# Token halves at the border of a gated convolution and an MLP, and two weight units of a conformer layer prepared early

### What does this kernel compute?

```python
# first block (DiT-like): gated convolution, then squared-ReLU MLP, both with pre- and postnorm
h_lat = h_lat + mod_lat[2] * rmsnorm(y_lat, g_post)            # y_lat: output of short_gated_conv
f_lat = squared_relu_mlp(modulate(rmsnorm(h_lat, g_pre_ff), mod_lat[3], mod_lat[4]), mlp_w_in[i], mlp_w_out[i])
...
# second block, layer 1 (after the even mixer and the FFN of layer 0)
def conformer_conv(h, w_pw1, dw_w, dw_b, ln_g, ln_b, w_pw2):
    a, g = jnp.split(h @ w_pw1, 2, axis=-1)
    u = a * jax.nn.sigmoid(g)
    u = causal_dwconv(u, dw_w, dw_b)                           # 31 taps
    u = jax.nn.silu(layer_norm(u, ln_g, ln_b))
    return u @ w_pw2
```

### What does the change do?

At the first border the work is cut into token halves of 256. TensorE multiplies units 14 and 15 for the first half of the tokens, then for the second, and so the first two MLP units; the sums with ones, both roots, the update of X and the modulation are done for one half and then for the other. The modulation columns (`mod_columns`) come after units 12 and 13, and the four fillers go. The gating of Y stays on VectorE. Semaphores that are done with are used again for the steps of the first half. At the conformer's border the weights of units U_PW1 and U_PW1 + 1 get buffers of their own (WHX, WLX), are loaded and split within the FFN ahead, and the loads and splits of the later units keep their places or move up by one.

```diff
+        RAWX = at("RAWX", 172.625, [P, 8, UW])
+        WHX = [at("WHX_0", 128, [P, 8, UW], F32R), at("WHX_1", 148.5, [P, 8, UW], F32R)]
+        WLX = [at("WLX_0", 136, [P, 8, UW], F32R), at("WLX_1", 156.5, [P, 8, UW], F32R)]
...
+            def first_conf_unit(n):
+                if n == 0:
+                    sp.wait_ge(s_mm, U_EOUT + 4)
+                else:
+                    sp.wait_ge(s_fl, 3)
+                for h in range(2):
+                    sp.dma_start(RAWX[:, :, h * P:h * P + P], pw1[:, :, h, n * P:n * P + P]).then_inc(s_fw, 16)
...
+                    if layer == 0 and first < 8:
+                        first_conf_unit(first // 4)
...
+            add_front(4)
+            add_front(5)
+            add_back(4)
+            add_back(5)
...
+            def shift_half(c, half):
+                t, y, h = (t_t, t_y, t_h) if half == 0 else (sp_t, sp_y, sp_h)
+                n_t, n_y = (T_T, T_Y) if half == 0 else (8, 8)
+                act.wait_ge(t, n_t + c + 1)
+                act.activation(TF[:, c % 2, tokens(half)], TA[:, c % 2, tokens(half)], ACT.Identity, scale=sc_(S_GS1 + c),
+                               bias=sc_(S_MOD + 24 + c)).then_inc(y, 1)
+                act.wait_ge(y, n_y + c + 1)
+                act.activation(XH[:, c, tokens(half)], TF[:, c % 2, tokens(half)], ACT.Copy).then_inc(h, 1)
...
+            for n in (4, 6):
+                square_half(n, 0)
+                square_half(n + 1, 0)
+                gate_half(n, 0)
+                gate_half(n + 1, 0)
+            first_rms(0)
+            second_rms(0)
+            hi_half(U_MLP, 0, 0)
+            square_half(4, 1)
+            square_half(5, 1)
+            hi_half(U_MLP, 0, 1)
+            act.wait_ge(s_sm, 19)
+            shift_half(0, 0)
+            gate_half(4, 1)
+            gate_half(5, 1)
+            shift_half(1, 0)
+            square_half(6, 1)
+            square_half(7, 1)
+            gate_half(6, 1)
+            gate_half(7, 1)
             hi_half(U_MLP + 1, 1, 0)
-            rms(ST_Y0, 1.0 / D, S1_BANK)
+            shift_half(2, 0)
             hi_half(U_MLP + 1, 1, 1)
-            act.wait_ge(s_ss, ST_X1 + 1)
-            act.activation(SQ[:, :], TF[:, 0, :], ACT.Ln, scale=1.0 / D).then_inc(s_ln, 1)
-            act.wait_ge(s_ln, ST_X1 + 1)
-            act.activation(SQ[:, :], SQ[:, :], ACT.Exp, scale=-0.5).then_inc(s_r, 1)
-            act.wait_ge(s_sm, 19)
-            split_shift(1, S_GS1, S_MOD + 24)
+            shift_half(3, 0)
+            first_rms(1)
+            shift_half(4, 0)
+            shift_half(5, 0)
+            second_rms(1)
+            shift_half(6, 0)
+            shift_half(7, 0)
+            for c in range(DC):
+                shift_half(c, 1)
...
+                            act.wait_ge(s_fw, 48 + 32 * n)
+                            for k in (slice(0, 4), slice(4, 8)):
+                                act.activation(WHX[n][:, k, :], RAWX[:, k, :], ACT.Copy).then_inc(s_fh, 1)
...
-            hi_half(U_PW1, 0, 0)
             square(ST_X3, 4, X[:, 4, :])
             square(ST_X3, 5, X[:, 5, :])
-            hi_half(U_PW1, 0, 1)
             square_half_pair(0)
             half_rms(0)
             split_half_pair(0, 0)
             half_rms(1)
             split_half_pair(0, 3)
             split_half_pair(1, 0)
-            hi_half(U_PW1 + 1, 1, 0)
+            early_hi(2, 0)
             split_half_pair(1, 1)
-            hi_half(U_PW1 + 1, 1, 1)
...
+            def evict_half(u, half):
+                n0, j = 2 * (u - 12), u % 2
+                if half == 0:
+                    dve.wait_ge(t_mm, T_MM + u - 13)
+                else:
+                    dve.wait_ge(s_mm, u + 1)
+                for c in range(2):
+                    dve.tensor_copy(Y[:, n0 + c, tokens(half)], PS_[:, 2 * j + c, tokens(half)]
+                                    ).then_inc(*((t_ev, 1) if half == 0 else (s_xu, 1)))
+                if half == 0:
+                    dve.wait_ge(t_ev, T_EV + n0 - 2)
+                else:
+                    dve.wait_ge(s_xu, 8 * ST_Y0 + n0 + 2)
+                    dve.tensor_copy(sc_(S_DUMP), sc_(S_EPS)).then_inc(s_ev, 1)
+                for n in (n0, n0 + 1):
+                    dve.wait_ge(*((x_sp, n - 2) if half or n < 6 else (t_xsp, T_XSP + n - 5)))
+                    stt(cross_half(n, half), Y[:, n, tokens(half)], sc_(S_2MG0 + n), X[:, n, tokens(half)], ALU.mult, ALU.mult
+                        ).then_inc(*((t_xp, 1) if half == 0 else (x_p, 1)))
...
+            def second_sum(half):
+                v, r, (step, n) = TF[:, 0, tokens(half)], R[:, tokens(half)], ((t_v, T_V), (x_v, 0))[half]
+                if half == 0:
+                    dve.wait_ge(t_r, T_R + 1)
+                    dve.wait_ge(t_x23, T_X23 + 2)
+                else:
+                    dve.wait_ge(s_r, ST_Y0 + 1)
+                    dve.wait_ge(x_23, 2)
+                tt(v, PS_[:, S2_BANK, 0:TH], r, ALU.mult).then_inc(step, 1)
+                dve.wait_ge(step, n + 1)
+                tt(v, PS_[:, COL_BANK, TH:T], v, ALU.add).then_inc(step, 1)
+                dve.wait_ge(step, n + 2)
+                tt(v, v, r, ALU.mult).then_inc(step, 1)
+                dve.wait_ge(step, n + 3)
+                dve.wait_ge(s_ms, 2)
+                stt(v, PS_[:, S0_BANK, tokens(half)], float(D), v, ALU.mult, ALU.add
+                    ).then_inc(*((t_ss, 1) if half == 0 else (s_ss, 1)))
+            def gated(c, half):
+                y = Y[:, c, tokens(half)]
+                tt(y, y, R[:, tokens(half)], ALU.mult).then_inc(*((t_pn, 1) if half == 0 else (s_pn, 1)))
+            def updated(c, half):
+                dve.wait_ge(*((t_pn, T_PN + c + 1) if half == 0 else (s_pn, c + 1)))
+                stt(X[:, c, tokens(half)], Y[:, c, tokens(half)], sc_(S_MG0 + c), X[:, c, tokens(half)], ALU.mult, ALU.add
+                    ).then_inc(*((t_xu, 1) if half == 0 else (s_xu, 1)))
+            def scaled(c, half):
+                if c == 0:
+                    dve.wait_ge(*((t_r, T_R + 2) if half == 0 else (s_r, ST_X1 + 1)))
+                dve.wait_ge(*((t_xu, T_XU + c + 1) if half == 0 else (s_xu, 8 * ST_X1 + c + 1)))
+                tt(TA[:, c % 2, tokens(half)], X[:, c, tokens(half)], SQ[:, tokens(half)], ALU.mult
+                   ).then_inc(*((t_t, 1) if half == 0 else (sp_t, 1)))
+            def next_chunk(c, half):
+                dve.wait_ge(*((t_h, T_H + c + 1) if half == 0 else (sp_h, 8 + c + 1)))
+                tt(XL[:, c, tokens(half)], TF[:, c % 2, tokens(half)], XH[:, c, tokens(half)].bitcast(F32), ALU.subtract
+                   ).then_inc(*((t_x, 1) if half == 0 else (s_x, 1)))
+                if c + 2 < DC:
+                    updated(c + 2, half)
+                    if c + 3 < DC:
+                        gated(c + 3, half)
+                    scaled(c + 2, half)
+            evict_half(14, 0)
+            add_half_square(4, 0)
+            add_half_square(5, 0)
+            evict_half(15, 0)
+            add_last_pairs(0)
+            second_sum(0)
+            gated(0, 0)
+            gated(1, 0)
+            gated(2, 0)
+            evict_half(14, 1)
+            updated(0, 0)
+            updated(1, 0)
+            scaled(0, 0)
+            scaled(1, 0)
+            lo_half(U_MLP, 0, 0)
+            next_chunk(0, 0)
+            lo_half(U_MLP, 0, 1)
+            add_half_square(4, 1)
+            add_half_square(5, 1)
+            next_chunk(1, 0)
+            evict_half(15, 1)
+            next_chunk(2, 0)
+            add_last_pairs(1)
+            lo_half(U_MLP + 1, 1, 0)
+            next_chunk(3, 0)
+            lo_half(U_MLP + 1, 1, 1)
+            next_chunk(4, 0)
+            second_sum(1)
+            next_chunk(5, 0)
+            next_chunk(6, 0)
+            gated(0, 1)
+            gated(1, 1)
+            gated(2, 1)
+            updated(0, 1)
+            updated(1, 1)
+            scaled(0, 1)
+            scaled(1, 1)
+            next_chunk(7, 0)
             for c in range(DC):
-                dve.wait_ge(sp_h, 8 + c + 1)
-                tt(XL[:, c, :], TF[:, c % 2, :], XH[:, c, :].bitcast(F32), ALU.subtract).then_inc(s_x, 1)
-                if c == 0:
-                    gated(2)
-                if c + 2 < DC:
-                    updated(c + 2)
-                if c + 3 < DC:
-                    gated(c + 3)
-                if c + 2 < DC:
-                    scaled(c + 2)
-                if c == 2:
-                    lo_half(U_MLP + 1, 1, 1)
+                next_chunk(c, 1)
...
+                            for half, k in enumerate((slice(0, 4), slice(4, 8))):
+                                dve.wait_ge(s_fh, 2 * n + half + 2)
+                                tt(WLX[n][:, k, :], RAWX[:, k, :], WHX[n][:, k, :].bitcast(F32), ALU.subtract
+                                   ).then_inc(s_fl, 1)
...
-            lo_half(U_PW1, 0, 0)
+            dve.wait_ge(s_lo, halves(U_PW1, 0))
```

(162 more changed lines are left out.)

138 lines of the change are left out of this document (86 added, 52 removed).

### What does the profiler show before the change?

The page is one execution under the profiler, slowest core; times in us unless marked ns, Lnnn a source line. Parts: engine busy times, 40 slices in busy tenths (PEclk is TensorE's granted clock), DMA queues, the critical chain, the costliest instruction groups (busy, mean ns, idle before and its releaser), DMA issues.

```text
span 1704.0 us, 21691 instructions
## 1 busy us (share of the span) xinstructions
PE 1684.6 (99%) x7761; PEld 1378.0 (81%) x7761; DVE 1095.3 (64%) x1674; ACT 692.0 (41%) x992; POOL 162.1 (10%) x160
## 2 busy tenths in 40 slices
PE   8999999999999999999999999999999999999999
PEld 7888878888888788888888888887756888888888
DVE  6799885353535586755653663679998666366374
ACT  4322362232323336644432432457666443243243
POOL 1000400000000042100000000005881000000000
PEclk9999999999999999999999999999999999999999
DMA  8676413323333133403233322232211333323222
GB/s 282 222 238 218 130 57 124 99 99 99 117 99 99 50 99 100 126 26 99 98 99 99 98 99 98 79 94 77 73 50 50 99 98 99 99 98 99 78 83 87
DMA packets 184994, 180.46 MB, mean 106 GB/s; under 512 B 3888, under 2 KB 182324, under 8 KB 184924
## 3 DMA queue, kind: packets, MB, share of 16 engines
q1 hardware_dynamic: 184924, 179.54, 33.3%
HBM read 173.15 MB, written 2.10 MB: 103 GB/s over the span
## 4 chain that ended last, share of the span: by engine, by line
PE 88%; DVE 7%; issue 2%; ACT 1%; POOL 1%; DVEq 0%; POOLq 0%; DMA 0%; SPq 0%; ACTq 0%
PE PSUM L1806 23%; PE PSUM L1808 23%; PE PSUM L1807 23%; DVE PSUM L1738 3%; POOL CP L620 1%; DVE WL L1119 1%; PE PSUM L2187 1%; PE PSUM L2219 1%; PE PSUM L2220 1%; PE PSUM L2218 1%; PE PSUM L1838 1%; PE PSUM L1896 1%; PE PSUM L1840 1%; PE PSUM L1839 1%; PE PSUM L2251 1%
## 5 line engine op out<-in xcount | busy, mean ns | idle before, releaser
L660 ACT ACTIVATE WH<-RAW 128x1024 fp32r<-128x1024 f32 x274 | 281.7, 1052 | 719.5 <-PE PSUM L1808 681.2
L1806 PE MATMUL PSUM<-XH,WH 128*128 128x512 f32 x1152 | 449.9, 391 | 0.0
L1808 PE MATMUL PSUM<-XH,WL 128*128 128x512 f32 x1152 | 448.7, 389 | 0.0
L1807 PE MATMUL PSUM<-XL,WH 128*128 128x512 f32 x1152 | 448.7, 389 | 0.0
L1119 DVE TENSOR_TENSOR WL<-RAW,WH 128x1024 fp32r<-128x1024 f32 x274 | 336.4, 1250 | 7.9 <-ACT WH L660 7.7
L1806 PEld LDWEIGHTS PSUM<-XH,WH 128*128 128x128 f32 x1152 | 216.4, 188 | 45.4 <-issue 0.7
L1807 PEld LDWEIGHTS PSUM<-XL,WH 128*128 128x128 f32 x1152 | 216.4, 188 | 45.3 <-issue 0.7
L1808 PEld LDWEIGHTS PSUM<-XH,WL 128*128 128x128 f32 x1152 | 216.4, 188 | 44.9
L1806 PE MATMUL PSUM<-HH,WH 128*128 128x512 f32 x632 | 246.9, 391 | 0.4
L1808 PE MATMUL PSUM<-HH,WL 128*128 128x512 f32 x632 | 246.2, 390 | 0.0
L1807 PE MATMUL PSUM<-HL,WH 128*128 128x512 f32 x632 | 246.2, 389 | 0.0
(11 more groups left out here) (386 smaller groups left out, 2045.8 us busy)
## 6 DMA issues: line engine op xcount, KB each, us to landing
RAW<-in_ffn_w_up SPq DMA_DIRECT2D x44, 1024.0 KB, 5.1
ARAW<-in_ada_w SPq DMA_DIRECT2D x24, 1024.0 KB, 5.3
RAW<-in_mlp_w_in SPq DMA_DIRECT2D x16, 1024.0 KB, 5.3
RAW<-in_mlp_w_out SPq DMA_DIRECT2D x16, 1024.0 KB, 4.9
RAW<-in_ffn_w_down SPq DMA_DIRECT2D x16, 1024.0 KB, 5.0
RAW<-in_sc_w_in SPq DMA_DIRECT2D x9, 1024.0 KB, 5.1
RAW<-in_even_w_in SPq DMA_DIRECT2D x8, 1024.0 KB, 5.6
RAW<-in_odd_w_pw SPq DMA_DIRECT2D x16, 512.0 KB, 5.3
```

Of the source, the lines that this page charges most:

```text
L660: act.activation(WH[:, j, a:b, :], RAW[:, j, a:b, :], ACT.Copy).then_inc(s_hi, 1)
L1806: pe.matmul(o, wh, mh[:, k, :], start=(k == 0), stop=False)
L1807: pe.matmul(o, wh, ml[:, k, :], start=False, stop=False)
L1808: mm = pe.matmul(o, wl, mh[:, k, :], start=False, stop=(k == kn - 1))
```

### What were the times without the change?

| | |
|---|---|
| median of three runs | 1706.46 us |
| the profiled execution: its own time, span | 1705.78 us, 1704.0 us |
| busy: TensorE matmul, VectorE, ScalarE, GpSimd | 1684.6, 1095.3, 692.0, 162.1 us |
| chain that ended last: TensorE, VectorE | 88%, 7% |
| granted TensorE clock, mean | 0.999 |

### What did the forecast say?

TensorE was taken to bound the kernel almost everywhere, VectorE at the conformer's border; 7 us lost at the first border less 2 gained at the conformer made about 5 us slower, 1711.5 us, range 1702.5 to 1716.5.

### What happened to the run time?

New time over old: 1.0068, so slower.

With the change the kernel takes 1717.59 us (median of 4 runs, 1717.30 to 1718.48), against 1706.43 us in the same comparison: 11.2 us slower, ratio 1.0068, 95% interval 1.0056 to 1.0080. The profiled execution has a span of 1715.8 us.

A forecast was written before the change was run, and what follows sets the result against it.

The forecast's parts named there:

- 7 us lost at the first border: First border: the pair of units ends some 7 us (between 3 and 10) later, gain and overhead included.
- 2 us gained at the conformer: Conformer's border: two splits, 2.36 us, leave VectorE's chain, and TensorE's waits for it shrink by about 2 us.
- 6.5 us of fillers and waits to win: First border, TensorE: some 4.6 us of fillers and waiting plus about 1.9 us in two MLP units, at most 6.5.
- 2.5 us of slower half matmuls to pay: First border, TensorE: 256-column matmuls every 0.12 us instead of 0.1135 cost 2.5 us over four units of 96.
- TensorE stops about 11 us in pieces over the first half's chunks: First border: VectorE's chunk-halves, splits and evictions cannot match TensorE's chunk every 0.72 us; stops total about 11 us.
- 1.45 was forecast: First border, VectorE: a chunk-half costs about 1.45 us.
- Chunk 2 did wait behind ScalarE's squares: First border: squares of unit 15's second half stand ahead of chunk 2's modulation, waiting for VectorE's eviction; no separate size.
- The root did hold chunk 4 back: First border, ScalarE: the first root of the second half stands ahead of chunk 4; no separate size.
- 0.35 to 0.4 us for 256 columns: First border, VectorE: a 256-wide operation takes some 0.35 to 0.4 us.
- The other side: First half's chains keep pace with TensorE: 4 us won there, 2 at the conformer, 1700.5 us; faster by over 0.2%: 0.17.

The follow-up runs named there:

- the conformer part alone: The kernel before with only the conformer part of the change (two weight units loaded and split in the FFN ahead), first border untouched: 1703.59 us.
- four chunks first and the root later: The changed kernel, all work kept, with ScalarE's and VectorE's steps for chunks 0 to 3 first and chunks 4 and 5 modulated before the second half's root: 1710.19 us.
- part of VectorE's work thinned as well: The reordered kernel of 1710.19 us with VectorE's second-half products, added squares, pairs and four weight splits on 16 columns instead of 256: 1708.34 us.

### Why was the prediction right in direction and wrong in size?

**The main cause.** The border of gated convolution and MLP costs 14.0 us (1717.59 us with the change, 1703.59 us with the conformer part alone). There TensorE stands 11.7 us waiting for VectorE's low parts of the first half's chunks, against 0.4 us in the kernel before. About half of the cost is the order of the two queues that feed it: the second half's squares, eviction and root and the weight splits stand ahead of chunks that are due, so that ScalarE idles 5.3 us for VectorE and then VectorE 2.2 us for ScalarE. With the same work in another order, four chunks first and the root later, the kernel took 1710.19 us: 7.4 us of the 14.0 came back, with the clock and the place of GpSimd's additions that go with the order. The other half was not removed by any run that kept all the work.

**Direction and conformer: right.** The forecast was 5 us slower as 7 us lost at the first border less 2 us gained at the conformer; measured are 14.0 and 2.9. At the conformer the pair of splits (2.36 us) left VectorE's full chain and the time came back about one for one: TensorE's waits there, for the taps' input (UPAD) and of issue, went from 4.9 to 3.1 us.

**What the halves save and cost on TensorE: right.** The forecast gave 6.5 us of fillers and waits to win and 2.5 us of slower half matmuls to pay. From the end of unit 15 (220.5 us) to unit 18 (264.78 us) there are 44.3 us. The 192 half matmuls at 0.12 us are 23.0 us of them and the seven half-wide sums at 0.43 us are 3.0; without any loss unit 18 would start at 246.5 us, 3.9 us ahead of the kernel before, which is 6.5 less 2.5.

**The step that failed: "TensorE stops about 11 us in pieces over the first half's chunks, and the pair of units ends some 7 us later."** The idle time came out as sized (11.7 us by the waits), and a step chain of VectorE that runs undisturbed takes 1.40 us for a half chunk, where 1.45 was forecast. Chunk 2 did wait behind ScalarE's squares. The root did hold chunk 4 back, with VectorE idle for 5.3 us, but TensorE had other work and lost only 1.7 us, at chunks 5 to 7. The total is partly luck: it holds about 1.2 us that GpSimd caused and the forecast did not have. What failed is the price of the stops: the forecast took idle time for the whole loss, 11 less the 4 of gain and overhead. The loss is 44.3 - 26.0 = 18.3 us, and 18.3 - 3.9 = 14.4 us, by which unit 18, the first behind the border, started later (264.78 and 250.41 us). That is double the 7 us of the forecast and beyond its 3 to 10. What the forecast left out:

- The clock. Behind the wait for chunk 1 the granted clock was at 0.50, for chunks 1 to 3 and most of the second half's seven sums, which lie on the path. The sums took 4.6 us where they need 3.0. With fillers in the gaps the clock stayed at 1.00, and the kernel took 2.1 us less.
- GpSimd beside VectorE. VectorE's steps were priced at 0.35 to 0.4 us for 256 columns, from a row in which GpSimd stood still. Ahead of chunk 1 three took 0.94 us while GpSimd added. With GpSimd's additions cut to a column, the kernel took 2.1 us less. TensorE's waits at the border then came to 10.5 us in place of 11.7.
- Restarts. Part of the loss is neither idle by the profile nor clock: behind each of the seven waits the second matmul starts 0.19 to 0.39 us behind the first (0.12 elsewhere, 0.21 at the lower clock), and 0.66 us of issue stand ahead of unit 18, where the kernel before has none. This part was only read from the rows, and not isolated.

The runs overlap (the clock stayed up when the stops were filled), so their gains are not to be added.

**The other side.** The forecast's way to faster, half chains that keep pace, did not come about even in the best order: 1710.19 us. A half chunk takes VectorE 1.4 us there, and TensorE needs 0.72 us for one unit's share of it. Before, a full chunk took VectorE 2.47 us and the two units together 2.7 us, so they were balanced. The first half alone, with only unit 16 to multiply, halves TensorE's work for a chunk again. In the best order 6.6 us remain (4.7 with part of VectorE's work thinned as well). The rows of its trace say where: from the end of unit 15 to unit 18 it has 36.6 us (221.4 to 257.99), a loss of 10.6 us over the same 26.0, and 10.6 - 3.9 = 6.7. The four chunks take 5.0 us in place of 2.9, a wait of 0.8 us stands ahead of them and one of 2.6 us for the sum of squares behind them, the sums take 5.6 us in place of 3.0, and a last wait and the issue ahead of unit 18 take 0.7 us each. The last 1 us or so lies behind the waits, as above. So the imbalance shows in about 2 us only, and the second half's sum of squares and the lower clock in 5. No run isolated these; an order in which both units take each chunk at once was not tried.

On the price of a small step the Trainium skill, page "VectorE: DVE Perf Modes", section "The TRN2 errata", gives a float32 `tensor_tensor` of N columns (N + 151)/0.96 ns, checked there at 512 and 2048 columns. That makes 691 ns for 512 and, as an estimate, 424 ns for 256; the traces have 0.69 and 0.42 us and agree. Two halves thus hold the engine longer than one whole: a chunk took VectorE 2.47 us whole and 2 x 1.40 us in halves.

### What carries over to other kernels?

Cutting a border in halves doubles the number of chunks that are due and brings a second stream of work into the same in-order queues. Write down, for each engine, what stands ahead of each due chunk, and let nothing of the second half stand there until TensorE has enough to do; here that order was worth 7.4 us of 14.0. Price a stop of TensorE as its idle time plus what the clock and the restarts cost behind it, here 18.3 us for 11.7 idle, look whether TensorE has other work while a chunk is late (here it had at chunk 4), and price VectorE's steps by the rows in which the same neighbours are busy.

### What did the runs show of the hardware?

GpSimd's additions slowed VectorE's steps with two SBUF inputs: `tensor_tensor` of 256 columns took 0.94 us beside GpSimd's additions of 0.77 to 0.91 us, and 0.41 to 0.42 us without. The Trainium skill, page "SBUF — State Buffer", section "Who interferes with whom", says that a VectorE instruction with two SBUF inputs contends with a GpSimd instruction that reads SBUF. The slow steps and their return to 0.41 us agree. The copies from PSUM showed nothing of the kind: a pair of 256 columns took 0.74 us at 206.84 us, beside GpSimd's additions (206.60 to 208.2), and 0.75 us at 227.28 us, without them.

TensorE's granted clock was 1.00 up to 226 us and 0.50 behind the wait for chunk 1, 2.4 and 1.2 GHz; with ten unread matmuls in the same gaps it stayed at 1.00. From the first to the last start of a chunk's six matmuls it took 0.67 us at the upper level and 1.24 us at the lower. In the kernel before, too, the clock was at 0.50 from 224 to 227 us, amid its last two fillers and behind the 32 matmuls of one column of `mod_columns`.
